# Filling dealt out by its length in the attention stage of a two-layer hybrid block

**Profile.** One profiled execution on the slowest core, in us unless ns is written; L12 is line 12 of the kernel. 1 busy time (PEld: TensorE's weight loads), 2 busy tenths in 40 slices (PEclk: granted clock), 3 DMA queues, 4 the chain that ended last, 5 costly groups with the idle time before them and its releaser, 6 DMA issues. The chain is left out here.

```text
span 2179.3 us, 27589 instructions
## 1 busy us (share of the span) xinstructions
PE 1855.2 (85%) x11060; PEld 1532.4 (70%) x11060; DVE 1085.9 (50%) x1536; ACT 985.8 (45%) x1306; POOL 778.7 (36%) x428
## 2 busy tenths in 40 slices
PE   5588894889999989889998867788498999899988
PEld 4467684878887767668887646666486777676777
DVE  4536466467666644534113034557759655443123
ACT  5545533345354435343553135555236455454551
POOL 1122323544434233333375102334145433333383
PEclk9889996999999999999999988899699999999999
DMA  6122222411221221123334212223121212222343
GB/s 265 30 59 81 71 72 88 136 58 49 76 69 53 61 66 63 63 80 104 101 114 159 68 51 69 73 64 97 40 69 53 73 59 63 63 76 74 108 140 126
DMA packets 76414, 178.86 MB, mean 82 GB/s; under 512 B 6464, under 2 KB 29312, under 8 KB 76160
## 3 DMA queue, kind: packets, MB, share of 16 engines
q1 hardware_dynamic: 34272, 122.46, 18.3%
q10 hardware_dynamic: 42016, 54.63, 7.4%
HBM read 156.00 MB, written 21.07 MB: 81 GB/s over the span
## 5 line engine op out<-in xcount | busy, mean ns | idle before, releaser
L1833 POOL TENSOR_TENSOR wLs<-raw,wHs 128x1024 fp32r<-128x1024 f32 x210 | 525.0, 2504 | 981.1 <-ACT wHs L818 980.9
L457 PE MATMUL banks<-hH,wHs 128*128 128x512 f32 x1984 | 609.3, 369 | 42.9 <-DVE hL L425 21.3
L457 PE MATMUL banks<-hL,wHs 128*128 128x512 f32 x1984 | 586.9, 358 | 0.0
L457 PE MATMUL banks<-hH,wLs 128*128 128x512 f32 x1984 | 584.7, 356 | 0.0
L457 PEld LDWEIGHTS banks<-hH,wHs 128*128 128x128 f32 x1984 | 332.5, 194 | 116.5 <-issue 30.7
L457 PEld LDWEIGHTS banks<-hL,wHs 128*128 128x128 f32 x1984 | 330.0, 194 | 57.8 <-issue 4.2
L457 PEld LDWEIGHTS banks<-hH,wLs 128*128 128x128 f32 x1984 | 328.2, 193 | 55.5
L818 ACT ACTIVATE wHs<-raw 128x1024 fp32r<-128x1024 f32 x210 | 220.9, 1054 | 273.0 <-DMA raw<-wstream 272.8
L1423 DVE SCALAR_TENSOR_TENSOR acc<-padc,vecs,acc 128x783 f32<-128x783 f32 (+1 forms) x240 | 302.2, 1315 | 0.0
L807 ACT ACT_TABLE_LOAD x189 | 242.5, 1283 | 28.1 <-DVE GR L1478 11.0
L852 ACT ACTIVATE Pa<-banks,stat 128x768 f32<-128x768 f32 (+1 forms) x80 | 64.6, 813 | 134.7 <-DVE stat L1383 133.5
(11 more groups left out here) (240 smaller groups left out, 2466.3 us busy)
## 6 DMA issues: line engine op xcount, KB each, us to landing
raw<-wstream SPq DMA_DIRECT2D x210, 512.0 KB, 3.6
araw<-wstream SPq DMA_DIRECT2D x16, 512.0 KB, 12.6
E<-g_rows ACTq DMA_DIRECT2D x16, 384.0 KB, 6.7
parked_logits<-sg ACTq DMA_DIRECT2D x16, 384.0 KB, 4.1
egb<-eg_rows ACTq DMA_DIRECT2D x20, 256.0 KB, 4.1
inb<-intra_rows ACTq DMA_DIRECT2D x20, 256.0 KB, 4.4
parked_logits<-sg ACTq DMA_DIRECT2D x16, 256.0 KB, 4.1
xs<-xT SPq DMA_DIRECT2D x8, 384.0 KB, 11.4
```

What stands on the lines that cost most here:

```text
L457: last = pe.matmul(out[:, a:b], w, m[:, kt, a:b], start=(kt == 0 and j == 0), stop=(kt == kts - 1 and j == 2))
L1833: pool.tensor_tensor(wL[w % RING][:, :], raw[w % RING][:, :], wH[w % RING][:, :].bitcast(F32), ALU.subtract).then_inc(*tick("pool", "lo", v))
```

**Starting point.**

- time, median of 3: 2182.56 us
- the profiled execution's own time: 2181.11 us
- its span: 2179.3 us, 27589 instructions
- TensorE matmul busy: 1855.2 us (85%)
- VectorE busy: 1085.9 us (50%)
- ScalarE busy: 985.8 us (45%)
- GpSimd busy: 778.7 us (36%)
- mean granted TensorE clock: 0.924 of full speed

**Computes.**

```python
def diff_softmax_attend(q, K, V, lam):
    s = jnp.einsum('bqhmd,bkhmd->bhmqk', q, K).astype(jnp.float32)
    p = jax.nn.softmax(s, axis=-1)
    att = p[:, :, 0] - lam * p[:, :, 1]
    return jnp.einsum('bhqk,bkhe->bqhe', att.astype(V.dtype), V)
...
shift, scale, gate = jnp.split(jax.nn.silu(c) @ w_ada + b_ada, 3, axis=-1)
...
proj = jnp.einsum('btnw,nwd->btnd', y, w_branch)
gates = jax.nn.sigmoid(gate_logits.reshape(gate_logits.shape[0], gate_logits.shape[1], N_BRANCH, D_MODEL))
return jnp.sum(gates * proj, axis=2) @ w_out
```

**Modification.** The list of items changes, and nothing else. `apportion` replaces `weave` in the attention: filling goes only ahead of value items, each of which gets an equal share of the filling's total length, by a table of lengths in columns (`length`). An item of filling goes in once the middle of it falls inside the share dealt so far. The ten conditioning pairs of layer 0 are dealt two, two, three and three to the four heads and woven into each head's filling, where before one stood after every thirteenth item up to the last branch.

```diff
+def length(it):
+
+    k, l = it[0], it[1]
+    n = TOK if l == 0 or k == "vunit" or k == "qunit" and it[3] == "ak" else SEQ
+    return {"gate": n, "park": n, "branch": n, "qunit": n, "vunit": n, "ada": 256, "qsum": 128, "qrot": 96}.get(k, 64)
+
+
+def apportion(att, fill):
+
+    slots = sum(x[0] == "pv" for x in att)
+    total, given, passed, out, fill = sum(map(length, fill)), 0, 0, [], list(fill)
+    for x in att:
+        if x[0] == "pv":
+            passed += 1
+            while fill and (given + length(fill[0]) / 2) * slots <= total * passed:
+                given += length(fill[0])
+                out.append(fill.pop(0))
+        out.append(x)
+    return out + fill
...
         for h in range(NT):
-            mid += weave(att[h], side[h]) + [("aout", l, h)]
+            q = len(late) // (NT - h)
+            mid += apportion(att[h], weave(side[h], late[:q]) if q else side[h]) + [("aout", l, h)]
+            late = late[q:]
...
-        out += weave(mid, late)
+        out += mid
```

**Estimate beforehand.** TensorE was taken to bound the attention stages: 22 us of waits removed plus 12 us of clock, less 11 us of new waits, net about 23 us faster, giving 2160 us, range 2138 to 2184.

**After the run.** The kernel now needs 0.76% more time.

The kernel after the change takes 2198.53 us (median of six runs, 2193.57 to 2205.54), the kernel before 2181.7 us (six runs, 2176.85 to 2183.71). The ratio is 1.0076 with a 95% interval of 1.0062 to 1.009: slower by about 17 us, where 2160 us was forecast.

What follows compares the result with a forecast made beforehand.

Steps and rivals of the forecast that it cites:

- the conditioning pairs that move from the tail and head 0's opening into the heads neither gain nor cost: Layer 0's conditioning pairs: moving them was claimed to cost 0 us, since the work itself is the same.
- the waits of value items for VectorE's mixing would shrink: Value items, both layers: about six of eight TensorE waits for VectorE would go, 22 us of 29.7.
- The wait of 5.17 us ahead of the second head's fourth value item: Layer 0: TensorE waited 5.17 us behind only a score item and short head sum; a long projection ahead would fill it.
- two score items side by side make the first filling product wait for the exponentials: Head starts, both layers: score items take all score banks, so three more heads each wait, 11 us added.
- The net of the dealing by length: Attention of both layers: stalls removed and clock regained, less new waits at head starts, about 23 us gained.
- 12 us of clock for six stalls: TensorE after value-item stalls: each stall gone also saves some 2 us of lower clock, 12 us in all.
- The way to the other side that was named: Head boundaries: ScalarE stalls of 5 us or more in eight heads eat the gain, 2190 us; slower overall given 0.13.

**Why the prediction was wrong.**

The main cause: the change put conditioning pairs straight ahead of value items in layer 0. In a pair's item ScalarE waits for two weights, of which the second can be fetched only once the pair is done; then it takes the pair's row out of its PSUM bank, and only then comes the copy of the transposed probabilities. TensorE waited 25.2 us behind that in six places: 13.4 us for the copy (3.65, 4.39 and 5.33 us ahead of value products) and 11.8 us for the bank of the pair's row (3.22 us ahead of a value product, 5.07 and 3.53 us ahead of scores). With the pairs one projection earlier the kernel took 2168.76 us against 2198.53; with the order kept and ScalarE not held in those items, 2158.2 us; with the old dealing and only the pairs moved ahead of value items, 2195.52 us against 2180.83 before.

A gain of 23 us was forecast and a loss of 17 measured. Some 23 us of the 40 between them are the pairs' new places: not holding ScalarE in the pairs' items is worth 40.3 us after the change and 17.3 us before it. The other 18 or so are the dealing itself, whose gain was put too high. The split is rough: by the profiles some 5.0 us of the 40.3 and 5.5 us of the 17.3 lie in stretches where nothing was changed, and aren't explained.

- The step that failed: "the conditioning pairs that move from the tail and head 0's opening into the heads neither gain nor cost". Their work is indeed the same, 2.2 us of TensorE each. But an item is work on every engine, and only TensorE's share was priced. Weaving a head's pairs into its filling puts the last of them at the filling's end, and dealing all filling ahead of value items makes that end the place right before the head's last value item: in each of the four heads. In the first three heads the value product there waits for the copy that ScalarE makes after the pair, 13.4 us; in the fourth the last pair's transposes wait 7.24 us for its row, where 6.21 us stood in the tail before. Three other pairs stand ahead of value items inside the heads, and cost the 11.8 us for the bank. Layer 1, with no pairs, has no wait ahead of a value product.
- That the waits of value items for VectorE's mixing would shrink was right, the size a little off: 22 us of 29.7 were expected to go, 16.4 went (29.7 to 13.3 us over both layers). The wait of 5.17 us ahead of the second head's fourth value item, which the prediction read closely, went fully, and 5.07 us of waiting for ScalarE came up two instructions later.
- That two score items side by side make the first filling product wait for the exponentials was right: 11 us more was expected, 13.6 us came (3.6 to 17.2 us over both layers).
- The net of the dealing by length, 23 us expected, was mis-sized: it is 5.3 us where neither order has ScalarE held up (2158.2 against 2163.49 us). The 12 us by which the kernel with the pairs one projection earlier beats the kernel before aren't the dealing alone: they can hold a part of the 17.3 us that the old order paid. The sum had 12 us of clock for six stalls. By the profile, layer 1's attention gains 7.2 us, 3.9 in waits and 3.3 in busy time at a granted clock of 0.97 in place of 0.96; in layer 0's attention, with ScalarE held in neither, the clock is 0.96 in both orders, and the change costs 5.4 us there for three more pairs of 2.2 us each: next to nothing from the dealing itself. The sum also left out two waits: projections for the copy, 5.2 us in layer 0 and 5.1 us with ScalarE not held, and scores in layer 1, 6.4 us before and 9.9 after.
- The way to the other side that was named, stalls on ScalarE at the heads' ends for want of filling after the last value item, gave 2190 us. It saw the engine, and the place of three of the six waits; that its time lies near the measured one is luck, as its reason was another: the filling that stands ahead, not the filling that is missing behind.
- The lower clock goes with the waits: 0.95 to 0.92 over layer 0's attention, and 0.96 when ScalarE was no longer held. Of the 43.8 us that this edit gave back there, TensorE's waits, summed from the timeline, account for 33.2 us (70.1 to 36.9); most of the rest is matmuls at the higher clock (busy time 435.68 to 424.94 us).

The Trainium skill says in "PSUM — Partial Sum Buffer", section "Engine vs sequencer instructions", that ScalarE's queue is strictly first in, first out. By that a copy that is ready can't pass a split that still waits, and the trace agrees: the copy ran at 704.65 us, right behind the pair's row, though its transposes ended at about 701.

**What to carry to other kernels.**

When filling is dealt out, price an item on every engine that walks the list, above all what it makes an in-order engine wait for, and ask what stands behind it there: here a short item that takes two of a prefetch ring's four buffers held ScalarE until the next fetch landed. Keep such an item a long product away from whatever needs that engine soon, or take the prefetch out of it; the second was worth 17 us even in the kernel before. The Trainium skill advises in "DMA: Bandwidth & Descriptors", section "Rules for kernel authors", to issue a transfer early and wait for it late; ScalarE's loop waited early, and moving that wait into the next projection's item bore the advice out (2180.83 to 2163.49 us).

**What the runs showed that was not expected.**

A wait that the view puts down to "issue" was a wait for another engine: the 3.65 us ahead of the first head's last value product ended with ScalarE's copy, and in the kernel where only the pairs moved the same wait is named as that copy (3.73 us). The 5.07 us ahead of scores ended with the pair's row, while the copy was still running. Also unexpected was how much the kernel before lost to the same hold-up with a projection behind nearly every pair: 17.3 us, of which 13.5 us lie in layer 0's attention and tail by the profile.
